# A hybrid S5 / HGRN2 / sparse-attention / MoE block: the third quarter of the S5 recurrence is issued earlier on DVE

## What was changed

In the DVE program of each layer `scan(2)` moves from behind `turned(3)` to behind `turned(1)`, ahead of the wait for the hgrn norm's reciprocal root. No instruction is added or removed, and no other engine's program changes.

```diff
                 turned(1)
+                scan(2)
                 dve.wait_ge(S("ho_rms"), L)
                 ho8 = ho.rearrange("p b (h k) -> p (b h) k", k=HG_K)
                 ins = dve.tensor_tensor(ho8, full(dve, "ho", l)[:, :].rearrange("p (g k) -> p g k", k=HG_K),
                                         wide(hrr, (P, 8, HG_K)), ALU.mult)
                 taken_by(("ho", l), ins)
                 dve.tensor_tensor(ho, ho, hgs, ALU.mult).then_inc(S("ho_ready"), 1)
                 turned(3)
-                scan(2)
                 turned(5)
                 scan(3)
```

## What the kernel has to compute

```python
def s5_branch(u, ...):                      # 16 groups x 64 complex states
    bu_re, bu_im = einsum(ug, bb_re), einsum(ug, bb_im)
    h_re, h_im = scan(h_t = a * h_{t-1} + bu_t)          # complex recurrence over 256 tokens
    y = einsum(h_re, c_re) - einsum(h_im, c_im)
    y = gelu(y + d_skip * u)
    return (y * sigmoid(y @ w_glu + b_glu)) @ w_out

def hgrn2_branch(...):
    ...                                     # o: [tokens, 4 heads, 64]
    o = rms_norm(o, norm_g) * silu(g_out)
    return o @ w_out

def dsa_branch(...):                        # o = softmax(logits) @ v, weights transposed first
```

## Baseline

| what | before |
|---|---|
| time, median of 3 | 1679.96 us |
| the profiled execution's own time | 1676.65 us |
| its span | 1674.8 us |
| PE busy | 1640.2 us (98%) |
| DVE busy | 1355.4 us (81%) |
| PE's share of the chain that ended last | 89% |
| granted PE clock, mean | 0.992 |
| granted PE clock, 164.3 to 179.1 us | 1.00 |
| granted PE clock, 182.5 to 185.2 us | 0.67 |
| granted PE clock, 606.6 to 610.2 us | 0.53 |

### Profiler output for the unedited kernel

The page is one execution under the profiler, slowest core; times in us unless marked ns, Lnnn a source line. Parts: engine busy times, 40 slices in busy tenths (PEclk is TensorE's granted clock), DMA queues, the critical chain, the costliest instruction groups (busy, mean ns, idle before and its releaser), DMA issues.

```text
span 1674.8 us, 22649 instructions
## 1 busy us (share of the span) xinstructions
PE 1640.2 (98%) x8865; PEld 1395.6 (83%) x8865; DVE 1355.4 (81%) x1228; ACT 986.5 (59%) x863; POOL 305.9 (18%) x390
## 2 busy tenths in 40 slices
PE   8999999999999999999999999999999999999997
PEld 8887879999898878788888888888888888888885
DVE  4778884454577988788999888898888998989997
ACT  4215424534332543577777777777777777777774
POOL 7827310790423641000000000000000000000000
PEclk9999999999999999899999999999999999999999
DMA  9442366555444235699999899999999999999992
GB/s 285 136 134 64 126 220 208 193 184 177 130 130 150 79 118 185 233 379 371 351 368 386 319 365 376 363 365 372 335 370 370 358 364 336 365 376 363 369 375 109
DMA packets 224885, 454.63 MB, mean 271 GB/s; under 512 B 7338, under 2 KB 69852, under 8 KB 224780
## 3 DMA queue, kind: packets, MB, share of 16 engines
q1 hardware_dynamic: 223168, 448.33, 75.4%
q0 software_dynamic: 1504, 4.82, 1.0%
q10 hardware_dynamic: 108, 0.03, 0.0%
HBM read 452.09 MB, written 1.05 MB: 271 GB/s over the span
## 4 chain that ended last, share of the span: by engine, by line
PE 89%; DVE 6%; POOL 2%; ACT 1%; issue 1%; POOLq 0%; DVEq 0%
PE bank L1085 85%; PE bank L1568 1%; PE bank L1324 1%; PE bank L1170 1%; ACT prob L922 0%; DVE h_att L1800 0%; POOL sp L759 0%; PE bank L1652 0%; POOL him L764 0%; POOL hre L758 0%; PE bank L1334 0%; DVE xi L1864 0%; DVE lk L1784 0%; DVE lq L1783 0%; DVE xr L1861 0%
## 5 line engine op out<-in xcount | busy, mean ns | idle before, releaser
L1712 DVE TENSOR_TENSOR split<-raw,split 128x2048 fp32r<-128x2048 f32 x336 | 767.7, 2293 | 88.9 <-ACT split L824 84.4
L824 ACT ACTIVATE split<-raw 128x2048 fp32r<-128x2048 f32 x336 | 646.5, 1924 | 189.2 <-PE bank L1085 189.2
L1085 PE MATMUL bank<-split,xe_h 128*128 128x512 f32 x1792 | 575.0, 393 | 1.1 <-DVE xe_l L2054 1.1
L1085 PEld LDWEIGHTS bank<-split,xe_h 128*128 128x128 f32 x1792 | 336.4, 188 | 72.3 <-DVE split L1712 2.0
L1085 PE MATMUL bank<-split,xe_l 128*128 128x512 f32 x896 | 349.0, 390 | 0.0
L1085 PE MATMUL bank<-split,et_h 128*128 128x512 f32 x896 | 286.3, 390 | 0.0
L676 POOL TENSOR_SCALAR stat<-stat 128x1 f32<-128x1 f32 (+1 forms) x10 | 2.6, 261 | 1158.0 <-DVE stat L2149 982.6
L1085 PEld LDWEIGHTS bank<-split,et_h 128*128 128x128 f32 x896 | 168.2, 188 | 34.7
L1085 PEld LDWEIGHTS bank<-split,xe_l 128*128 128x128 f32 x896 | 168.4, 188 | 33.4
L1085 PE MATMUL bank<-split,et_l 128*128 128x512 f32 x448 | 174.4, 389 | 0.0
L1704 DVE TENSOR_TENSOR split<-raw,split 128x2048 fp32r<-128x2048 f32 x33 | 79.1, 2401 | 81.3 <-ACT split L816 81.3
(11 more groups left out here) (424 smaller groups left out, 2387.7 us busy)
## 6 DMA issues: line engine op xcount, KB each, us to landing
raw<-in_moe_w_gate_dram SPq DMA_DIRECT2D x112, 1024.0 KB, 7.1
raw<-in_moe_w_up_dram SPq DMA_DIRECT2D x112, 1024.0 KB, 7.3
raw<-in_moe_w_down_dram SPq DMA_DIRECT2D x112, 1024.0 KB, 6.7
raw<-in_w_in_dram SPq DMA_DIRECT2D x36, 1024.0 KB, 5.2
raw<-in_ffn_w_gate_dram SPq DMA_DIRECT2D x11, 1024.0 KB, 5.4
raw<-in_ffn_w_up_dram SPq DMA_DIRECT2D x11, 1024.0 KB, 5.5
raw<-in_ffn_w_down_dram SPq DMA_DIRECT2D x11, 1024.0 KB, 5.3
raw<-in_w_o_dram SPq DMA_DIRECT2D x8, 1024.0 KB, 5.2
```

Source lines behind the costliest of these rows:

```text
L824: act.activation(whi[(N_SPLIT + j) % SPLIT], raw[s], ACT.Copy).then_inc(S("hi_full"), 1)
L1085: ins = pe.matmul(dst, lhs, rhs, start=start, stop=stop)
L1712: dve.tensor_tensor(wlo[m], raw[s], whi[m].bitcast(F32), ALU.subtract).then_inc(S("lo_full"), 1)
```

## Forecast, written ahead of the run

TensorE was taken to bound the run: 6.0 us delay less 3.3 us old wait gives 2.7 us per layer, 5.4 us in two, trimmed to 5.2 us for a less disturbed scan, so 1685.2 us, range 1680.5 to 1689.0.

## Measured

Run time stayed within half a per cent, up by 0.18%.

| what | before | after |
|---|---|---|
| time, median of 20 runs | 1678.34 us | 1680.31 us |
| ratio to before | | 1.0018 (95% interval 1.0010 to 1.0027) |
| the profiled execution's own time | 1676.65 us | 1678.99 us |
| its span | 1674.8 us | 1677.2 us |
| PE busy | 1640.2 us | 1642.1 us |

By the ratio the change costs 0.18%, or 3.0 us (1.7 to 4.5 us) of 1678.34; the two medians lie 2.0 us apart. The engine that bounds the run waits less in `ssm_out(3)` and more in `ssm_out(0)`.

The account below looks back on a forecast made before the run.

Parts of the forecast that it names:

- The main cause of the slowdown: At bank 4, `ssm_out(0)` must wait for the product reading `ho`, now behind `scan(2)`: about 6.0 us late.
- The old wait of 3.3 us for GpSimd at `ssm_out(3)` vanishes: At `ssm_out(3)`, TensorE arrives about 185.1 us instead of 179.1, with GpSimd's pair 3 ready: 3.3 us saved per layer.
- TensorE was otherwise busy in this stage: In this stage TensorE has only one wait per layer, 3.3 us in `ssm_out(3)`, 6.6 us in both layers.
- `ssm_out(0)` starts about 6.0 us late: On TensorE, `ssm_out(0)` moves from 148.9 us to behind the product ending at 154.9, delaying everything behind it.
- 2.7 us net: Loss per layer on TensorE: 6.0 us delay at `ssm_out(0)` less the 3.3 us wait gone at `ssm_out(3)`.
- the way to a smaller loss that was named: On DVE, moved `scan(2)` takes only its old 7.95 us: delay 4.0 us, 0.7 net per layer, 1681.4 us.
- The guess: On DVE, moved `scan(2)` runs beside GpSimd's pair 1 and takes 9.9 us, priced after `scan(3)` at 10.0 us.
- The clock was called neutral: TensorE's low clock (0.67 and 0.53 for some 3 us) follows the new wait instead, at about the same price.
- The start of the sum: Time of the kernel before, 1679.96 us from three runs, to which the forecast added 5.2 us.

Follow-up runs that it names:

- the second trace of the kernel before: The kernel before, run and traced again with no edit: 1674.83 us in one run.
- the variants: Other banks with the changed or the old DVE order, norm first, only the rotation moved: ratios 0.9970, 1.0020, 1.0019, 0.9984 to the kernel before.

## Review

### Why the direction was right and the size wrong

The kernel went from 1678.34 to 1680.31 us, 0.18% slower (interval 0.10 to 0.27%), where 1685.2 us, 5.2 us slower, was forecast, with a range from 1680.5 us; the measured time lies 0.2 us below it.

**The main cause of the slowdown was named rightly.** TensorE can't write the S5 output (`ssm_out(0)`) into PSUM bank 4 before DVE's first product of the hgrn norm has read it, and that product now stands behind the whole third quarter of the recurrence. In the second layer TensorE stood there 6.1 us in one trace and 7.4 us in another. With the same DVE order and other banks, so that nothing on TensorE waits behind the moved scan, the kernel took 1671.75 us, 5.0 us faster than before. With only the six rotation products ahead of the norm's product, TensorE waited 1.1 us and the kernel took 1673.98 us, 2.7 us faster than before. With the norm's product put first again, but the scan ahead of the next copy of transposed weights, that copy's bank held TensorE 6.2 us and the loss was the same 0.19%.

**The old wait of 3.3 us for GpSimd at `ssm_out(3)` vanishes: right.** No trace of the changed kernel has it in either layer. Where the forecast let GpSimd's last pair take 14.7 us as before, which would have made it ready just in time, it took 10.6 us in the first layer (168.7 to 179.2 us). In that layer the wait was worth less than forecast, since the second trace of the kernel before shows 1.9 us there. The forecast said that TensorE was otherwise busy in this stage; the first trace of before has one more wait, 0.8 us per layer for ScalarE ahead of the attention output, which the changed kernel has as well.

**The step that failed: "`ssm_out(0)` starts about 6.0 us late", 2.7 us net, taken for both layers.** In the first layer the wait was 0.7 and 2.4 us in two traces. In the closest pair of traces (the second one of each kernel, alike in clock and timing up to the change) the layer had lost 0.4 us at the end of the stage instead of 2.7. The forecast took TensorE's arrival, 148.9 us, from a single trace in which the clock stayed full until 182 us. The second trace of the unchanged kernel, and all six traces of the changed kernel and of the variants tried beside it, have TensorE at half clock (1.2 GHz) from about 130 us, ahead of the change, for 10 to 14 us. TensorE then reaches this point at 150.6 to 152.4 us, while DVE, which began the stage 3 us earlier, is through with the copy ahead of the moved scan at 141.0 instead of 144.3 us. In the old order DVE stood 6.06 us waiting for transposed weights; the moved scan fills that hole, and so costs TensorE little.

**In the second layer the same step came out too low.** There TensorE's wait was 7.4 us in the closest pair, and the layer lost 4.4 us. The moved scan had been priced at 9.9 us and took 11.3 us, in the first layer from 141.0 to 152.3; the way to a smaller loss that was named, a scan of 7.95 us, didn't happen. The guess was that it would be slowed as much as the fourth quarter had been, 10.0 us, which was taken to run wholly beside GpSimd. But GpSimd was done at 165.9 us there, and the last pair of scans, 1.24 us, ran alone. Beside the moved scan GpSimd's work on the quarter before ran through both pairs of scans, 3.25 and 3.29 us, where undisturbed pairs take 1.27 and 1.25. The changed kernel, first layer, a DVE difference of two SBUF tiles alone and beside GpSimd:

```profile
124.26 0.69 DVE L1864 TENSOR_TENSOR xi<-sv,sv 128x512 f32<-128x512 f32 x1
144.44 1.42 DVE L1864 TENSOR_TENSOR xi<-sv,sv 128x512 f32<-128x512 f32 x1
145.38 1.60 POOL L760 TENSOR_TENSOR him<-xr,sin_t 128x512 f32<-128x512 f32 x1
```

The Trainium skill, page "SBUF — State Buffer", section "SBUF: two separate sides", says that DVE and GpSimd share a port pair as an exclusive lock when a DVE operation has two SBUF inputs and the GpSimd operation reads SBUF. The traces agree: such a DVE operation took 0.69 us alone and 1.42 us beside GpSimd, and a product with one PSUM input took 0.68 to 0.69 us in either case.

**The clock was called neutral: about right, to within 1 us, for the low clock that follows the wait.** In the second layer of the changed kernel the longer wait (first line) was followed by half clock (second line; the columns are start:end, length, busy time and count of PE, PEld, DVE, ACT and POOL, granted clock, DMA share, GB/s):

```profile
572.50:579.50 7.00, 0.99 (x10) 0.75 (x7) 6.97 (x5) 1.19 (x2) 5.84 (x4) 0.90 0.00 0
579.50:584.00 4.50, 4.38 (x12) 2.11 (x13) 1.29 (x2) 0.00 (x0) 0.66 (x1) 0.50 0.00 0
```

The matmuls of `ssm_out(0)` and the transposes behind them ran at half speed. From TensorE's arrival at `ssm_out(0)` to gate chunk 10 this layer took 3.5 us longer than in the first trace of before (573.5 to 614.2 against 573.0 to 610.1 us). The wait is 2.8 us longer than the old one (6.1 against 3.3), so 0.7 us is left for the clock and small ends.

**The start of the sum was 1.6 us high.** The forecast counted from the median of three runs, 1679.96 us; over 20 runs the kernel before has 1678.34. With that start alone, 5.2 us would have given 1683.5 us, and the lower end of the range 1678.9 us, below the measured time.

**What this accounts for, and what stays open.** The two errors of the failed step nearly cancel: 0.4 us in the first layer and 4.4 in the second make 4.8 us, and 4.6 us in the spans of that pair, close to the 5.4 us that the forecast had. The first pair of traces gives 4.1 us at gate chunk 10 of the second layer and 2.4 us in the spans. The 20 runs give 3.0 us, with 1.7 and 4.5 us as bounds. So the split by layers doesn't explain why the medians lie closer together than the closest pair. That pair isn't typical: the traced execution of before took 1674.83 us, 3.5 us less than that kernel's median (another execution with it, which has no trace, took 1678.42), while that of the changed kernel, 1679.29 us, is 1.0 us below its own. Of the 35 executions of before that the variants were compared with, ten had a mean granted clock of 0.992 and a median of 1676.2 us, and thirteen had 0.988 and 1680.0 us. Both traces of before are of quicker executions (0.992 and 0.990), so none shows what a slower one loses, or how long TensorE would wait in it. The clock near 680 us doesn't settle it either. In the first pair the changed kernel was at half for 10.2 us there and before for 13.7 us, and 1.7 us came back. In the closest pair the changed kernel was at half for 3.4 us longer than before (13.7 against 10.2), and the difference grew by only 0.3 us.

### What to carry to other kernels

Before work is moved ahead on one engine, look at which buffers the work that it overtakes would have released, and who waits for them; here one product of 0.7 us held a bank that the bounding engine needed, and 11 us of DVE work were put in front of it. Either move only about as much as fits before the bounding engine arrives (six products, a wait of 1.1 us, 2.7 us faster than before), or move the buffer as well (5.0 us faster). A bank's new place has its own reader: the same new banks with the old DVE order made TensorE wait 8.3 us for another product. And where slack of 1 to 6 us decides, take the meeting point of two engines from more than one trace.

### What the runs showed of the hardware that was not expected

TensorE's clock fell to half at about 130 us while its records show it busy for 12.0 of the 12.0 us before; it was streaming matmuls of 256 columns, and then 24 of 64 columns. One of the two traces of the unchanged kernel shows this fall (0.66 from 130 to 145 us), the other doesn't (1.00), so the same program meets it or not by execution. The Trainium skill, page "TensorE: Matmul & The Clock Gate", section "Part 1: The HAM clock gate", says that this gate has two levels only and that the place of a change varies from run to run because the chip's activity window doesn't reset with the kernel. The traces agree with the two levels: their clock records hold only full and half clock. That a fall comes in one trace and not in the other is more than a shifted place, and what sets it off isn't shown. The first 64 matmuls of these two traces took 15.4 and 12.5 us; the profile gives a granted clock of 1.00 for both stretches, so that the clock made this difference isn't shown.

A low clock ahead of a stage need not cost its full time: it makes TensorE late, and then the waits for slower engines shrink. In the kernel before, the first layer's wait for GpSimd was 1.9 us with the fall ahead of it and 3.3 us without. In the changed kernel's second layer the wait for DVE was 6.1 us with a low stretch just ahead (0.58 from 557 to 561 us) and 7.4 us without.
